# Loads of a mixture-of-experts layer split over two issuing engines: down weights from ScalarE, gate/up weights from SyncE

### Which function is being tuned?

```python
def hybrid_layer(x):                       # x: 512 tokens x 1024
    x = x + concat(forgetting_attention, stick_breaking_attention) @ w_out
    h = rmsnorm(x, ffn_norm_g)
    x = x + moe_ffn(h)
    return rmsnorm(x, final_norm_g)

def expert(xb, e):                         # xb: the rows routed to expert e
    gu = xb @ w_gate_up[e] + b_gate_up[e]  # 1024 x 2048
    gate = min(gu[:, 0::2], 7); up = clip(gu[:, 1::2], -7, 7)
    act = gate * sigmoid(1.702 * gate) * (up + 1)
    return act @ w_down[e] + b_down[e]     # 1024 x 1024
```

### Which lines change?

SyncE leaves out parts 4 and 5 of experts 3 to 31. ScalarE issues them, both together, in item i for the expert of item i + 1, behind its second copy of turned activations and ahead of its read-out. It waits for `gu_free` at 4i + 3, which covers both slots. The source, the destination, the slot and the semaphore of every part are as before. Experts 0 to 2 and the loads of overflow items stay with SyncE.

```diff
+        def load_part(queue, e, j, place):
+            ...
+            queue.dma_start(dst, src).then_inc(landed[place], 16)
...
             def load(n, e=None):
-                load_part(n // PARTS if e is None else e, n % PARTS, n % SLOTS)
+                load_part(sp, n // PARTS if e is None else e, n % PARTS, n % SLOTS)
...
             for n in range(SLOTS, NE * PARTS):
                 i, j = (n - SLOTS) // PARTS, (n - SLOTS) % PARTS
+                if n // PARTS > FIXED and n % PARTS >= 4:
+                    continue
                 if j < 4:
                     sp.wait_ge(gu_free, 4 * i + j + 1)
                 else:
                     sp.wait_ge(down_free, 2 * i + j - 3)
...
                     copy_pair(1).then_inc(act_ready, 1)
+                if FIXED <= i < NE - 1:
+                    e = act.value_load(item_e[0:1, i + 1:i + 2], min_val=0, max_val=NE - 1)
+                    act.wait_ge(gu_free, 4 * i + 3)
+                    for n in ((i + 1) * PARTS + 4, (i + 1) * PARTS + 5):
+                        load_part(act, e, n % PARTS, n % SLOTS)
                 if i < NE - 1:
                     read_out(i, more)
```

More of the change, by code:

```diff
@@ L328, in prob_tile @@
             return wk[:, 4 + u % 2, :] if u < 32 else wk[:, u % 4, :]
+        def load_part(queue, e, j, place):
+            which = slice(e, e + 1) if isinstance(e, int) else bass.ds(e, 1)
+            if j < 4:
+                src = w_gate_up[which, j * 256:(j + 1) * 256, :].rearrange("a (p r) c -> p (a r c)", r=2)
+                dst = ring[:, ORDER[place], :]
+            else:
+                src = w_down[which, (j - 4) * 512:(j - 3) * 512, :].rearrange("a (q p r) c -> p (a q) (r c)", q=2, r=2)
+                dst = part(ring[:, ORDER[place], :], 2, 2 * D)
+            queue.dma_start(dst, src).then_inc(landed[place], 16)
         block = ctx.enter_context(nc.Block())
@@ L410, in _ @@
                     for j in range(PARTS):
-                        load_part(e, j, j)
+                        load_part(sp, e, j, j)
                 for t in range(NT):
```

### Where does the old version spend its time?

How to read it: one execution, slowest core, us unless ns; L and a number is a source line. 1 busy time by engine, 2 the same in 40 slices (tenths; PEclk the granted TensorE clock), 3 DMA queues, 4 the chain that set the end, 5 groups by cost and what they waited for, 6 DMA issues and landing times.

```text
span 1407.4 us, 18855 instructions
## 1 busy us (share of the span) xinstructions
PE 1302.0 (93%) x6926; PEld 518.1 (37%) x6926; DVE 470.9 (33%) x1295; ACT 261.6 (19%) x605; POOL 137.3 (10%) x183
## 2 busy tenths in 40 slices
PE   7999999999699999999999998989898989999873
PEld 4444545555233333333333333323232323333321
DVE  2024556445541343223242322323132423222213
ACT  2024445331010101011020101101010201011103
POOL 1000000036000001010010001010000001010100
PEclk9999999999799999999999999999999999999997
DMA  8122111035799899999999999999999999999984
GB/s 300 60 97 83 60 61 60 1 114 231 291 396 417 343 416 413 419 406 424 410 414 419 412 416 414 411 406 419 402 406 415 399 414 402 416 407 396 406 329 163
DMA packets 58986, 452.81 MB, mean 322 GB/s; under 512 B 11764, under 2 KB 11764, under 8 KB 25856
## 3 DMA queue, kind: packets, MB, share of 16 engines
q1 hardware_dynamic: 47936, 426.97, 73.6%
q0 software_dynamic: 7888, 16.94, 4.8%
q10 hardware_dynamic: 3024, 6.97, 1.3%
HBM read 444.92 MB, written 17.06 MB: 328 GB/s over the span
## 4 chain that ended last, share of the span: by engine, by line
PE 63%; DMA 28%; DVE 4%; ACT 2%; issue 1%; POOLq 0%; SPq 0%; DVEq 0%; ACTq 0%; POOL 0%
DMA ring<-in_w_gate_up_dram 22%; PE bank L1577 19%; PE bank L1600 8%; PE bank L1380 8%; PE bank L1623 7%; PE bank L1462 4%; PE bank L1377 4%; PE bank L1638 4%; DMA ring<-in_w_down_dram 3%; PE bank L1400 1%; PE bank L1437 1%; DMA ring<-acc_rows 1%; PE bank L1419 1%; PE bank L1606 1%; DMA h_rows<-ring 1%
## 5 line engine op out<-in xcount | busy, mean ns | idle before, releaser
L1577 PE MATMUL bank<-ring,big 128*64 128x512 f32 x2048 | 460.0, 599 | 33.6 <-DMA ring<-in_w_gate_up_dram 33.5
L1577 PEld LDWEIGHTS bank<-ring,big 128*64 128x64 f32 x2048 | 142.1, 137 | 334.1 <-issue 271.6
L1623 PE MATMUL bank<-ring,big 128*64 128x512 f32 x1024 | 240.7, 603 | 18.1 <-DMA ring<-in_w_down_dram 16.0
L1198 DVE TENSOR_SCALAR big<-bank 128x256 f32<-128x256 f32 x64 | 27.1, 423 | 420.8 <-PE bank L1577 420.0
L1623 PEld LDWEIGHTS bank<-ring,big 128*64 128x64 f32 x1024 | 67.8, 136 | 143.1 <-issue 130.9
L1600 PE MATMUL bank<-ring,big 128*32 128x512 f32 x1024 | 115.8, 594 | 0.0
L1380 PE MATMUL bank<-ring 128*128 128x512 f32 x256 | 113.0, 599 | 0.0
L746 ACT ACTIVATE big<-big 128x256 f32<-128x256 f32 x64 | 26.7, 418 | 462.1 <-DVE big L1198 462.1
L478 POOL TENSOR_TENSOR pausing<-onesrow 1x1 f32<-1x1 f32 x65 | 12.3, 189 | 873.4 <-DVE idx L1093 376.3
L1234 DVE TENSOR_SCALAR big<-bank,gate 64x512 f32<-64x512 f32 x32 | 24.1, 752 | 182.4 <-PE bank L1623 182.2
L1380 PEld LDWEIGHTS bank<-ring 128*128 128x128 f32 x256 | 48.6, 193 | 58.2 <-issue 58.2
(11 more groups left out here) (211 smaller groups left out, 1055.3 us busy)
## 6 DMA issues: line engine op xcount, KB each, us to landing
ring<-in_w_gate_up_dram SPq DMA_DIRECT2D x128, 2048.0 KB, 34.5
ring<-in_w_down_dram SPq DMA_DIRECT2D x64, 2048.0 KB, 36.7
ring<-in_w_in_dram SPq DMA_DIRECT2D x6, 2048.0 KB, 14.7
ring<-in_w_out_dram SPq DMA_DIRECT2D x2, 2048.0 KB, 8.2
ring<-in_x_dram SPq DMA_DIRECT2D x4, 512.0 KB, 6.2
ring<-negc_rows ACTq DMA_DIRECT2D x1, 2048.0 KB, 7.3
h_rows<-ring ACTq DMA_DIRECT2D x4, 512.0 KB, 4.3
acc_rows<-ring ACTq DMA_DIRECT2D x4, 512.0 KB, 10.8
```

Source lines behind the costliest of these rows:

```text
L1577: last = nc.tensor.matmul(sc_bank[p][h * PAIR:(h + 1) * PAIR, :], x[:, 2 * j + r, 0:PAIR], w[:, r, q * 512:(q + 1) * 512], start=False, st ...
L1623: last = nc.tensor.matmul(down_bank[half * PAIR:(half + 1) * PAIR, :], actT[:, q // 2, jj, (q % 2) * PAIR:(q % 2 + 1) * PAIR], w[:, q % 2, ...
```

### How fast was the old version?

| what | value |
|---|---|
| median of 3 runs | 1407.52 us |
| profiled execution, its own time | 1409.2 us |
| its span in the trace | 1407.4 us |
| PE (matmul) busy | 1302.0 us, 93% |
| DVE, ACT, POOL busy | 470.9, 261.6, 137.3 us |
| moved over the span | 452.81 MB, mean 322 GB/s |
| SyncE's queue (q1) | 426.97 MB, 73.6% of 16 engines |
| gate/up part, issue to landing | x128, 2048.0 KB, median 34.5 us |
| down part, issue to landing | x64, 2048.0 KB, median 36.7 us |
| chain that ended last | PE 63%, DMA 28%, DVE 4%, ACT 2% |

### What was expected?

The prediction took the weight stream as the bound: 0 us in the middle, 9.6 us more behind the last arrival, about 4 us back from the norms, net +5.5 us, giving 1413 us, range 1402 to 1423 us.

### What happened to the run time?

Change in run time: +1.2%.

The changed kernel takes 1425.21 us (median of 4 runs, 1420.89 to 1426.81) against 1407.73 us: ratio 1.012, 95% interval 1.0107 to 1.0132. That is 17.5 us slower, over three times the 5.5 us that were forecast and above the range. The profiled execution took 1426.81 us, its span is 1425.0 us.

What follows compares the result with a forecast made beforehand.

Steps and rivals of the forecast that it cites:

- the order of arrival at the end: Last item: gate/up part 3 instead of down part 5 arrives last, 9.6 us more, net +5.5 us after the norms.
- the stream of weights is the bound and keeps its end: Expert stage: DMA share 1.01 at 412 to 414 GB/s, no byte removed, last part arriving at the same time.
- TensorE in the middle only waits elsewhere: Middle of the expert stage: down parts land earlier, gate/up parts 2 and 3 up to two parts later, 0 us.
- the down parts land early and gate/up part 3 of the last item arrives last: Item 31: down parts share the engines on their own queue; the rest of the item follows the last part, 9.6 us more.
- the sum: End of kernel: 14.3 us from item 30 less a 1.06 us wait gives 13.3 us, 9.6 us more than 3.65.
- the forecast case: Item 31: gate/up part 3 arrives last, with the rest of the item, 13.3 us, behind it.
- The 4 us that should come back from the norms: Kernel end: norms of the other rows, formerly in the last item's way, fit into the wait; estimated 4 us back.
- ScalarE's two issues ahead of its read-out: Each item on ScalarE: the issues stand ahead of the read-out, which waits for the down matmuls anyway; no cost.
- late issues do not matter: Expert stage: down parts issued at an item's end still leave at least three or four parts in flight, 0 us.
- a second queue added no bandwidth: Rival: two queues lift the stage's rate 1%, 10 us over 980 us, giving 1403 us; chance of faster by over 0.2%: 0.14.

### Why was the prediction wrong?

Forecast were 1413 us, 5.5 us slower than before, from the order of arrival at the end; measured were 1425.2 us, 17.5 us slower. That the order of arrival at the end decides was right; which part arrives late, and how much work stands behind it, was not.

The main cause: once ScalarE issues the down weights on its own queue, the two queues move about the same number of packets. Gate/up weights go in packets of 16 KB and down weights in packets of 8 KB, so the down weights get a third of the bytes (297 packets with 2.29 MB against 294 with 4.21 MB in 16 us). They are also issued only at the end of the item before. They come late (down part 5 of item 30 landed 34 us after it was issued, and TensorE was ready for it after 25 us) while gate/up weights run ahead, and at the end of the kernel TensorE has 28.3 us of work behind its last wait for weights instead of 3.65 us. The loss needs all three together, the second queue, its small packets and the late issues: late issues on one queue cost 1.9 us, two queues with early issues 9.2 us, two queues with late issues and packets of 16 KB on both 2.7 us.

- That the stream of weights is the bound and keeps its end: right, to 2.5 us. The last part landed at 1388.2 us against 1385.7 us, though 620 to 820 us moved 397 GB/s instead of 414; from 420 us on it was 401 GB/s (to 1384 us) against 403 (to 1386 us).
- That TensorE in the middle only waits elsewhere, at no cost in time: right in effect. TensorE fell 24 us behind by item 12 and stayed 16 to 27 us behind, but that did not grow with the number of experts. With the split undone from expert 20 on, the lag was gone by the last item and the kernel took 1409.8 us, not the 1418 us of a loss in each expert.
- That the down parts land early and gate/up part 3 of the last item arrives last, with the rest of that item behind it: this step failed. It took for granted that the down parts, on a queue of their own, land early, and left out how two queues share an engine and that the down packets are half as large. TensorE waited for no gate/up part in the expert stage (0.0 us). The late part was down part 5 of item 30, and 28.3 us stood behind it, where the sum had 3.65 + 9.6 = 13.3 us. Two runs bring the forecast case about. With ScalarE issuing the down parts as early as SyncE did, gate/up part 3 of item 31 was the last one and the loss was 9.2 us, against 9.6 us in the sum before anything was given back. That these two agree is in part chance: the part came 4.2 us earlier than the last one before (1382.11 us against 1386.28 us), and 15.4 us stood behind it instead of 13.3 us, as 16 matmuls behind the wait ran slower. With down packets of 16 KB in the changed kernel, which puts the rows of a down part in another order, the late parts were gate/up parts and the loss fell to 2.7 us (1410.06 us, single runs up to 1417.5).
- The 4 us that should come back from the norms: this term was wrong. From the end of the last matmul to the end of the span it took 1407.4 - 1389.9 = 17.5 us before and 1425.0 - 1407.3 = 17.7 us after. The norms fit into no wait, since ScalarE's program begins them behind the last copy of turned activations (it waits for `turned` at 2 * NE): at 1404.77 us, 2.7 us after the last turn had ended, though the sums had been asked for at 1392.1 us and take 6.6 us to land.
- ScalarE's two issues ahead of its read-out: harmless, as said. In the profile they take 0.9 to 2.3 us, while the down matmuls that the read-out waits for last longer.
- That late issues do not matter: right for one queue only. With all parts on SyncE's queue but the down parts issued as late as in the change, the kernel took 1409.3 us against 1407.4 us.

The start of norms, kernel after, ScalarE's rows of the timeline:

```profile
1402.22 0.38 ACT L756 COPY big<-bank 128x256 f32<-128x256 f32 x1 [2.41 <-PE bank L1613]
1403.48 1.28 ACT L850 ACT_TABLE_LOAD   x1 [0.89 <-issue]
1404.77 1.06 ACT L854 ACTIVATE ring<-ring 128x1024 f32<-128x1024 f32 x1
```

What stays open: how the 17.5 us divide between the late issue and the small packets. No single one of them gives the loss, and their costs do not simply add. Also open is why the kernel with large packets spreads over 10 us.

### What carries over to other kernels?

In this kernel, bound by its weight stream, a second queue added no bandwidth (401 GB/s in the expert stage against 403 before); it replaced the order of arrival that the issues asked for by a share that went by packet size. Before splitting a stream, compare the packet sizes of the two queues, find the part that will arrive last, and count the work behind it: here a lag inside the stream was made up (1409.8 us with the old order back from expert 20 on), and a lag at its end was paid in full. The Trainium skill, "DMA: Bandwidth & Descriptors", section "Issuing engines are not separate DMA queues", says that DMAs of any issuing engine run on the same 16 engines and interleave, and that issuing on several engines only saves issue time. The two rates agree with that; the interleaving, together with the late issues, cost 17.5 us.

### What did the runs show of the hardware?

- Two queues with work moved about one packet for one, though one had packets of 16 KB and the other of 8 KB: 294 against 297 in 16 us, of which 257 and 280 carried weights.
- The sixteen DMA engines drifted apart: before, 25 to 30 us between the first and the last completion of one 2 MB part from item 13 on; after, up to 26 us in some items and 1 to 5 us in the last two. TensorE waits for the last one, so the gap in the mean rate (397 GB/s against 414 in one stretch) cost little.
- A long wait of TensorE costs more than its length. In the kernel after, the 16 matmuls behind the wait of 9.98 us took 5.26 us where they take 3.65 us at full clock; behind the wait of 6.87 us for the down part used at 759.15 us they took 6.27 us. With down parts issued early on the second queue, matmuls were busy 11.2 us longer than before while waits for weights were 3.5 us shorter. The granted clock of the stretch, kernel after:

```profile
1370.00:1380.00 10.00, 1.00 (x4) 0.38 (x6) 0.00 (x0) 0.00 (x0) 0.00 (x0) 0.60 0.99 420
1380.00:1390.00 10.00, 10.00 (x46) 3.21 (x44) 0.75 (x1) 0.69 (x1) 1.61 (x2) 0.89 0.66 242
```

A clock of 0.60 and 0.89 is a mix of the two levels, 1.2 and 2.4 GHz. Before, no wait for weights was above 2.4 us, and the stage from 420 to 1386 us had a clock of 1.00; after, from 420 to 1384 us, it had 0.97.

- The gathers of GpSimd, which share the engines too, took 13.3 us to land where they took 10.7 us. TensorE's waits for them were small in both (2.6 and 2.3 us).
